# One encoder step on one Trainium2 core: the feed-forward's two products as seven block products each

## The chip, the core and the metric

The kernel runs on one core of one Trainium2 chip. Its engines work side by side and meet through semaphores: TensorE (PE; its weight loads are listed as PEld), VectorE (DVE), ScalarE (ACT), GpSimd (POOL) and SyncE (SP), which here issues every DMA from one queue, in program order. The metric is the device time of one execution in microseconds (us).

## The reference, cut to what matters

One step of a one-layer streaming encoder in float32 works on 1088 token rows (1024 of a prompt, 64 of a running stream). Token mixing and memory attention come first and are not changed. The last part is the feed-forward:

```
h = rms_norm(x, g_ffn_pre)                      # 1088 x 1024
y = jnp.square(jax.nn.relu(h @ w1)) @ w2        # w1 1024 x 4096, w2 4096 x 1024
x = x + rms_norm(y, g_ffn_post)
```

## The kernel before

Every large product works on operands that are split in two: `hi` is the value rounded to fp32r (ACT's copy), `lo` is the rest (a subtraction on POOL or DVE). A product is the sum of three matmul passes: hi by hi, lo by hi, hi by lo.

`feed_forward` starts behind a barrier of all engines, with the normed tokens in SBUF, transposed, as `hth` and `htl` (128 x 8 x 1088). The 4096 hidden features are 32 tiles of 128, two in a step, 16 steps. In a step PE runs `up(s)` and then `down(s - 1)`:

- `up`: for each of the two tiles `gemm_features` (line 190) runs 8 slices of the model dimension by 3 passes by 3 token blocks (384, 384 and 320 columns): 144 matmuls a step. Of the first two tiles, two of the three blocks are done ahead, in the stage before (`next_product`).
- `down`: `products` (line 2381) holds 128 tokens of the activated features as weights and streams 512 columns of `w2`. For each of the 8 prompt tiles and each half of the output that is 2 tiles by 3 passes; for the 64 stream rows 4 matmuls a half: 104 matmuls a step. DVE adds each half into `f_y` in SBUF (`add`, line 2296).

ACT takes the relu out of PSUM (line 2241), DVE squares (line 2280), ACT and DVE split the result (lines 2250 and 2287), all for the next `down`. Weights come through `WeightStream`: SP loads a tile of 512 KB into one of two `raw` buffers (line 145), ACT writes `hi` (line 153), POOL `lo` (line 159), into four slots. SP's load of a tile waits only until `hi` and `lo` of the tile two places before it are made (`load`, lines 139 and 140):

```
            sync.wait_ge(self.hi_done, g + off - 1)
            sync.wait_ge(self.lo_done, g + off - 1)
```

The middle 14 steps are a hardware loop (`every_step`, line 2183). At the end the last two `down` steps run token tile by token tile with the closing norm, the residual and the store (`Epilogue`, lines 1588 to 1628) behind each.

## Time and profile before

| | |
|---|---|
| median of 3 runs | 1651.49 us (1650.96 to 1653.11) |
| span of the profiled execution | 1647.7 us, 3.8 us below that median |
| PE busy | 1560.6 us, 95% of the span |
| mean granted clock of PE | 0.989 of 2.4 GHz |
| feed-forward | from 876 us to the end |

The profiled execution's own time is its span and some microseconds outside it; the runs' median is taken for the whole. A matmul in the profile is as long as its passage through the array, so lengths overlap: what one costs is the distance from its start to the next one's. A row of the timeline gives start, length, engine, line, operation, names (written<-read), shape and count; the bracket at its end is the idle time of the engine before it and what ended that. A group of instructions gives busy us and mean ns.

### The profile page before, as it was taken

The page shows a single profiled execution, that of the slowest core. Times are in us where ns is not written, and L with a number is a line of the kernel's source. Part 1 is how long each engine was busy: PE and PEld are TensorE (multiplying, and loading weights), DVE is VectorE, ACT ScalarE, POOL GpSimd, SP SyncE. Part 2 cuts the span into 40 slices and gives each one's busy share as a digit, 9 for nine tenths or more (in the row PEclk, how much of TensorE's full clock was granted, in tenths as well). Part 3 has the DMA queues.
Part 4 walks back from the last instruction along what each step waited for, and adds up shares of the span by engine and source line. Part 5 has one row for each costly group of instructions (what it writes and reads, how often), then busy time and mean ns, then how long its engine had stood idle before and what let it go on. Part 6 is the DMA issues. An engine that isn't in the chain of part 4 may idle for free. (4 is left out here: it accounts for less than half of the span.)

```text
span 1647.7 us, 23104 instructions
## 1 busy us (share of the span) xinstructions
PE 1560.6 (95%) x8411; PEld 1359.8 (83%) x8411; DVE 896.7 (54%) x1517; ACT 621.7 (38%) x1283; POOL 474.1 (29%) x328
## 2 busy tenths in 40 slices
PE   5988999999799989999899999999999999999997
PEld 4965999878566668898678888999888999988886
DVE  6248999998556565416474344333444333444436
ACT  6356576963667742326343121211212121111121
POOL 5223111128766342110224111221211222112133
PEclk9999999999899999999999999999999999999999
DMA  6212311121111044230432101111110111111106
GB/s 210 73 65 63 85 52 39 52 67 52 53 31 31 14 141 140 64 115 14 146 123 85 50 26 51 51 43 46 38 50 26 51 51 38 51 38 40 37 29 196
DMA packets 88199, 108.29 MB, mean 66 GB/s; under 512 B 6080, under 2 KB 65216, under 8 KB 88128
## 3 DMA queue, kind: packets, MB, share of 16 engines
q1 hardware_dynamic: 88128, 107.35, 21.0%
q8 instruction: 44, 0.72, 0.2%
q14 instruction: 27, 0.22, 0.0%
HBM read 88.05 MB, written 19.28 MB: 65 GB/s over the span
## 5 line engine op out<-in xcount | busy, mean ns | idle before, releaser
L159 POOL TENSOR_TENSOR w_lo_ring<-w_raw_ring,w_hi_ring 128x1024 fp32r<-128x1024 f32 (+1 forms) x97 | 235.4, 2435 | 771.4 <-ACT w_hi_ring L153 770.8
L2296 DVE TENSOR_TENSOR f_y<-f_y,ps 128x512 f32<-128x512 f32 x252 | 172.9, 686 | 210.6 <-PE ps L2381 210.6
L190 PE MATMUL ps<-hth,w_hi_ring 128*128 128x320 f32 (+3 forms) x1144 | 265.0, 331 | 6.1 <-POOL w_lo_ring L159 3.0
L190 PE MATMUL ps<-hth,w_lo_ring 128*128 128x320 f32 (+3 forms) x1144 | 264.4, 331 | 0.0
L190 PE MATMUL ps<-htl,w_hi_ring 128*128 128x320 f32 (+3 forms) x1144 | 263.9, 330 | 0.0
L2381 PE MATMUL ps<-w_hi_ring,f_fh 128*128 128x512 f32 x576 | 225.5, 395 | 4.3 <-DVE f_y L2296 2.7
L2381 PE MATMUL ps<-w_lo_ring,f_fh 128*128 128x512 f32 (+1 forms) x576 | 219.5, 390 | 0.0
L190 PEld LDWEIGHTS ps<-hth,w_hi_ring 128*128 128x128 f32 (+1 forms) x1144 | 197.9, 188 | 9.4 <-issue 7.5
L2381 PE MATMUL ps<-w_hi_ring,f_fl 128*128 128x512 f32 x512 | 199.6, 390 | 0.0
L190 PEld LDWEIGHTS ps<-hth,w_lo_ring 128*128 128x128 f32 (+1 forms) x1144 | 197.9, 188 | 0.7
L190 PEld LDWEIGHTS ps<-htl,w_hi_ring 128*128 128x128 f32 (+1 forms) x1144 | 197.4, 187 | 0.6
L153 ACT ACTIVATE w_hi_ring<-w_raw_ring 128x1024 fp32r<-128x1024 f32 (+1 forms) x91 | 94.5, 1054 | 240.4 <-PE ps L2381 225.7
L2280 DVE TENSOR_TENSOR f_sq<-f_relu 128x384 f32<-128x384 f32 (+1 forms) x96 | 62.1, 677 | 191.9 <-ACT f_relu L2241 191.8
L2241 ACT ACTIVATE f_relu<-ps 128x768 f32<-128x768 f32 x64 | 36.5, 623 | 281.0 <-PE ps L190 280.9
L2381 PEld LDWEIGHTS ps<-w_hi_ring,f_fh 128*128 128x128 f32 x576 | 108.1, 188 | 38.2 <-DVE f_y L2296 13.3
L2381 PEld LDWEIGHTS ps<-w_lo_ring,f_fh 128*128 128x128 f32 (+1 forms) x576 | 104.7, 182 | 24.0
L1083 DVE TENSOR_SCALAR_CACHE_REDUCE p_junk<-mask,p_cand 128x512 uint8<-128x512 f32 (+3 forms) x132 | 117.0, 943 | 12.3 <-DVE p_bits L1107 12.0
L2381 PEld LDWEIGHTS ps<-w_hi_ring,f_fl 128*128 128x128 f32 x512 | 96.1, 188 | 19.2
L1412 DVE CUSTOM_DVE_ANT_0 h_s<-ps,mask 128x128 f32<-128x128 f32 (+8 forms) x72 | 52.2, 725 | 58.7 <-PE ps L1437 58.2
L2287 DVE TENSOR_TENSOR f_fl<-f_sq,f_fh 128x384 fp32r<-128x384 f32 (+1 forms) x96 | 64.8, 704 | 21.8 <-ACT f_fh L2250 21.8
L886 ACT ACTIVATE p_act_junk<-mask,p_neg_t 128x384 int8<-128x384 int16 (+5 forms) x96 | 73.3, 772 | 7.2 <-DVE mask L1120 7.2
L2250 ACT ACTIVATE f_fh<-f_sq 128x1088 fp32r<-128x1088 f32 x32 | 35.7, 1115 | 80.7 <-DVE f_sq L2280 80.7
(260 smaller groups left out, 2563.0 us busy)
## 6 DMA issues: line engine op xcount, KB each, us to landing
w_raw_ring<-in_w SPq DMA_DIRECT2D x64, 512.0 KB, 3.8
w_raw_ring<-in_w_in SPq DMA_DIRECT2D x24, 512.0 KB, 3.8
n_xin<-in_x_prompt SPq DMA_DIRECT2D x8, 512.0 KB, 5.7
w_raw_ring<-in_w_o SPq DMA_DIRECT2D x8, 512.0 KB, 4.0
oe_x<-in_x_prompt SPq DMA_DIRECT2D x8, 512.0 KB, 4.7
x<-oe_new SPq DMA_DIRECT2D x8, 512.0 KB, 5.2
me_x<-x SPq DMA_DIRECT2D x8, 512.0 KB, 4.1
x<-me_new SPq DMA_DIRECT2D x8, 512.0 KB, 5.0
```

Of the source, the lines that this page charges most:

```text
L153: act.activation(self.hi[:, slot, 0:width], self.raw[:, g % 2, 0:width], ACT.Copy).then_inc(self.hi_done, 1)
L159: pool.tensor_tensor(self.lo[:, slot, 0:width], self.raw[:, g % 2, 0:width], self.hi[:, slot, 0:width].bitcast(F32), ALU.subtract).then_in ...
L190: last = pe.matmul(c.ps[0:width, bank + b, 0:size], part[:, slot, k * width:(k + 1) * width], x[:, k, o:o + size], start=(k == 0 and n == ...
L886: act.activation(act_junk[0:r, j % 2, 0:n], act_scores(j, low), ACT.Sign, bias=neg_t[0:r, now, j:j + 1], accum_out=sums[0:r, j:j + 1]).the ...
L1083: dve.tensor_scalar(junk[0:P, j % 2, 0:LIM[t]], score(t), cand[:, j:j + 1].bitcast(F32), None, op, ALU.add, accum_out=count[:, j:j + 1]).t ...
L1412: dve.tensor_tensor_reduce(out=s.rearrange("p (b n) -> p b n", b=n), in0=ps[0:r, 2 * (g % 2):2 * (g % 2) + n, 0:LIM[i] // n], in1=c.mask[0 ...
L2241: act.activation(dst, src, ACT.Relu).then_inc(relu_done, 1)
L2250: act.activation(fh[:, s % 2, j, 0:T], sq[:, :], ACT.Copy).then_inc(f_hi, 1)
L2280: dve.tensor_tensor(sq[:, n], relu[:, n], relu[:, n], ALU.mult).then_inc(sq_done, 1)
L2287: dve.tensor_tensor(out, sq[:, n], fh[:, s % 2, j, n].bitcast(F32), ALU.subtract).then_inc(f_lo, 1)
L2296: dve.tensor_tensor(out, out, ps[:, u % 2, :], ALU.add).then_inc(y_added, 1)
L2381: last = pe.matmul(dst, x, w, start=(start and i == 0), stop=(stop and i == len(mms) - 1))
```

## The change

Both products of the feed-forward are made by seven block products where a product of two-by-two blocks has eight (Strassen's way, in the form with shared sums).

**First product.** The tokens are halved (two times 544) and the model dimension is halved (two times 512), which gives four quarters of `hth`/`htl`. The features are halved too: step `s` takes tile `s` and tile `16 + s`. DVE forms four sums of quarters, T1 to T4, each 128 x 2176, ahead of the products (`t_sum`, `t_low`; ACT `t_high`). In each step POOL forms four sums of the blocks of `w1` (128 x 512; lines 2416 to 2425), ACT makes `hi` and POOL `lo` of seven operands (line 2408). PE runs seven products `up(s, i)`, i from 0 to 6, each 4 slices by 3 passes by 2 blocks of 272 columns, 24 matmuls (line 2753). Steps 1 to 15 go this way; step 0 is done plainly, as before (`plain`). Product 2 is added in PSUM to product 0; the other sums over the products are made by DVE as it takes them out of PSUM (`mix_first`, `mix_middle`, `mix_last`), and DVE then forms four sums D1 to D4 of the activated blocks (`combine`) for the second product.

**Through DRAM.** Of every step seven blocks of 128 x 512 (A11, A12, A22 and S1 to S4) are stored to a new DRAM tensor `hd` and loaded again for the second product. SP's program for step `s` is: store A11 when it is squared; the six other blocks, each when DVE has made it; then the two tiles of `w1` of step `s + 1`.

**Second product.** Seven products `down(i, j, t)` of 16 feature tiles, 4 token tiles and 3 passes of 512 columns, 1344 matmuls (line 2776), which accumulate in PSUM over the 16 feature tiles. The outputs leave PSUM once per product. `w2` is loaded whole into SBUF in 1 MB pieces; its sums are made by DVE (`w2_combine`), the activated operand's `lo` by DVE (`h_low`), `w2`'s `lo` by POOL. Operands go through a ring of 8 slots, two for each (i, j). The 64 stream rows are multiplied apart, in plain f32 (`side`, line 2762): 32 feature tiles by two halves of the output, the halves on separate groups of 64 output columns of the array.

**The rest.** Five of the nine token tiles are finished by the epilogue during the last product, four behind it. Semaphores of the early stages are freed and cleared for reuse, so an order row can name a semaphore by an older name (`n_sq_done` is `mix_done`, `n_x_in3` is `c11_sq`, `n_x_in0` is `op_sum`). The hardware loop is gone: all steps are written out.

```diff
+FOLD = DFF // P // 2
+HALF_T = T // 2
+BLOCK_T = HALF_T // 2
+HALF_D = D // 2
+HALF_P = SEQ // 2
...
+def up_tiles(c):
+    w1 = c.w1[0].rearrange("(k p) n -> p k n", p=P)
+    return [w1[:, :, f * P:(f + 1) * P] for s in range(FOLD) for f in (s, FOLD + s)]
...
+    def slot_of(o):
+        return (o + 4) % OPS
+    def wait_slot(eng, o):
+        if 4 <= o < OPS:
+            eng.wait_ge(plain_done, 2)
+        elif o >= OPS:
+            eng.wait_ge(op_used, o - OPS + 1)
...
+            def load_up(s):
+                sync.wait_ge(op_lo, op_at(s, 0))
+                for n in (2 * s, 2 * s + 1):
+                    sync.dma_start(c.w.raw[:, w1_raw(n), :].rearrange("p (k n) -> p k n", k=KD), up_tiles(c)[n]).then_inc(c.w.loaded[w1_raw(n)], 16)
...
+            def store_first(s):
+                if s:
+                    sync.wait_ge(c11_sq, s)
+                else:
+                    sync.wait_ge(plain_sq, 1)
+                store(s, "A11", hq[:, 0, 0:HALF_P])
+            def store_rest(s):
+                sync.wait_ge(mix_done, mix_at(s, "D3"))
+                store(s, "S3", mixed[:, 2, :])
+                if s:
+                    sync.wait_ge(mix_done, mix_at(s, "R21"))
+                else:
+                    sync.wait_ge(plain_sq, 2)
+                store(s, "A12", hq[:, 1, 0:HALF_P])
+                store(s, "A22", hq[:, 1, HALF_P:SEQ])
+                sync.wait_ge(mix_done, mix_at(s, "D1"))
+                store(s, "S1", mixed[:, 0, :])
+                sync.wait_ge(mix_done, mix_at(s, "D2"))
+                store(s, "S2", mixed[:, 1, :])
+                sync.wait_ge(mix_done, mix_at(s, "D4"))
+                store(s, "S4", mixed[:, 3, :])
...
+            def load_h(q):
+                i, j = q // NJ, q % NJ
+                if q >= 4:
+                    sync.wait_ge(h_lo, q - 3)
+                else:
+                    sync.wait_ge(op_lo, UP)
+                sync.wait_ge(h_out[H_OPS[i]], 16 * (j + 1))
+                sync.dma_start(raw[:, q % 4, :], h_at_dram(H_OPS[i], j)).then_inc(h_in[q % 4], 16)
+            store_first(0)
+            store_rest(0)
+            for s in range(1, FOLD):
+                if s >= 2:
+                    store_rest(s - 1)
+                    load_up(s)
+                if s == FOLD - 1:
+                    sync.wait_ge(op_used, op_at(s, 0) + 1)
+                    for b in range(2):
+                        load_w2("11", b)
+                        load_w2("12", b)
+                    for q in range(4):
+                        load_h(q)
+                store_first(s)
+            sync.wait_ge(op_used, op_at(FOLD - 1, 2) + 1)
+            for b in range(2, 4):
+                load_w2("11", b)
+                load_w2("12", b)
+            store_rest(FOLD - 1)
+            for q in range(4, DOWN):
+                if q in (4, 6, 8, 10):
+                    load_w2("22", (q - 4) // 2)
+                if q in (16, 18, 20, 22):
+                    load_w2("21", (q - 16) // 2)
+                if q == NJ * LAST + 4:
...
+            for s in range(1, FOLD):
+                def low(i):
+                    o = op_at(s, i)
+                    pool.wait_ge(op_hi, o + 1)
+                    pool.tensor_tensor(op_l[:, slot_of(o), :], op_raw(s, i), op_h[:, slot_of(o), :].bitcast(F32), ALU.subtract).then_inc(op_lo, 1)
+                low(0)
+                base = 4 * (s - 1)
+                w1_loaded(pool, 2 * s)
+                w1_loaded(pool, 2 * s + 1)
+                if s > 1:
+                    wait_slot(pool, op_at(s, 5))
+                pool.tensor_tensor(s1_raw(s), raw[:, 2 * w1_raw(2 * s + 1), :], raw[:, 2 * w1_raw(2 * s + 1) + 1, :], ALU.add).then_inc(op_sum, 1)
+                pool.wait_ge(op_sum, base + 1)
+                pool.tensor_tensor(op_raw(s, 3), s1_raw(s), raw[:, 2 * w1_raw(2 * s), :], ALU.subtract).then_inc(op_sum, 1)
+                pool.wait_ge(op_sum, base + 2)
+                pool.tensor_tensor(op_raw(s, 1), raw[:, 2 * w1_raw(2 * s) + 1, :], op_raw(s, 3), ALU.subtract).then_inc(op_sum, 1)
+                if s == 1:
+                    for i in (1, 2, 3):
+                        low(i)
+                wait_slot(pool, op_at(s, 4))
+                pool.tensor_tensor(op_raw(s, 4), raw[:, 2 * w1_raw(2 * s), :], raw[:, 2 * w1_raw(2 * s + 1), :], ALU.subtract).then_inc(op_sum, 1)
+                if s > 1:
+                    for i in (1, 2, 3):
+                        low(i)
+                for i in (4, 5, 6):
+                    low(i)
+            for q in range(DOWN):
+                o = q_op(q) + 1
+                pool.wait_ge(op_hi, o + 1)
+                pool.tensor_tensor(op_l[:, slot_of(o), :], w2_raw(q // NJ, q % NJ), op_h[:, slot_of(o), :].bitcast(F32), ALU.subtract).then_inc(op_lo, 1)
+                if q in END_AT:
+                    e.pool_step(pool, END_AT[q])
...
+            for s in range(2, FOLD):
+                for i in range(7):
+                    high(s, i)
+                first_copy(s)
+                c11(s)
...
+            def leave(s, i, out, x):
+                dve.wait_ge(op_used, op_at(s, i) + 1)
+                dve.tensor_tensor(split2(out), split2(x), room(s, X_OF[i]), ALU.add).then_inc(mix_done, 1)
+            def square(s, name, x):
+                dve.wait_ge(mix_done, mix_at(s, name))
+                dve.scalar_tensor_tensor(out=x, in0=x, scalar=0.0, in1=x, op0=ALU.max, op1=ALU.mult).then_inc(mix_done, 1)
+            def mix_first(s):
+                dve.wait_ge(first_done, s)
+                leave(s, 3, early[:], first[:])
+                dve.wait_ge(mix_done, mix_at(s, "V"))
+                if s == 1:
+                    dve.wait_ge(op_lo, op_at(1, 5) + 1)
+                leave(s, 1, late3[:], early[:])
+                dve.wait_ge(mix_done, mix_at(s, "W3"))
+                leave(s, 4, early[:], early[:])
+            def mix_middle(s):
+                dve.wait_ge(mix_done, mix_at(s, "U3"))
+                dve.wait_ge(h_out["A22"], 16 * s)
+                leave(s, 5, hq[:, 1, HALF_T:T], early[:])
+                leave(s, 5, hq[:, 0, HALF_T:T], late3[:])
+                square(s, "C22", hq[:, 1, HALF_T:T])
+                square(s, "C12", hq[:, 0, HALF_T:T])
+                dve.wait_ge(mix_done, mix_at(s, "R12"))
+                dve.wait_ge(c11_sq, s)
+                combine(s, "D3")
+            def mix_last(s):
+                dve.wait_ge(h_out["A12"], 16 * s)
+                leave(s, 6, hq[:, 1, 0:HALF_T], early[:])
+                square(s, "C21", hq[:, 1, 0:HALF_T])
+                dve.wait_ge(mix_done, mix_at(s, "R21"))
+                combine(s, "D1")
+                combine(s, "D2")
+                combine(s, "D4")
+                for j in range(2):
+                    dve.tensor_copy(hs[:, FOLD * j + s, :], hq[:, j, SEQ:T]).then_inc(mix_done, 1)
+            t_sum(0, t1r, quarter(c.hth, 0, 1), quarter(c.hth, 0, 0))
+            t_sum(1, t1r, t1r[:], quarter(c.htl, 0, 1), ALU.add)
+            t_sum(2, t1r, t1r[:], quarter(c.htl, 0, 0))
+            t_sum(3, t2r, quarter(c.hth, 1, 1), t1r[:])
+            t_sum(4, t2r, t2r[:], quarter(c.htl, 1, 1), ALU.add)
+            t_sum(5, t3r, t2r[:], quarter(c.hth, 0, 0))
+            t_sum(5, t4r, quarter(c.hth, 1, 0), t2r[:])
+            t_low(t2l, t2r, t2h, 1)
+            t_sum(6, t3r, t3r[:], quarter(c.htl, 0, 0))
+            t_low(t1l, t1r, t1h, 2)
+            t_low(t3l, t3r, t3h, 3)
+            t_sum(7, t4r, t4r[:], quarter(c.htl, 1, 0), ALU.add)
+            dve.wait_ge(plain_sq, 2)
+            for name in PLAIN_MIX:
...
+            def h_low(q):
+                o = q_op(q)
+                dve.wait_ge(op_hi, o + 1)
+                dve.tensor_tensor(op_l[:, slot_of(o), :], raw[:, q % 4, :], op_h[:, slot_of(o), :].bitcast(F32), ALU.subtract).then_inc(h_lo, 1)
+            def w2_combine(q):
+                i, j = q // NJ, q % NJ
+                if i == 1:
+                    dve.wait_ge(w2_in[j // 4], W2_LOADS["22"])
+                    dve.wait_ge(side_mm, 1 + j // 8)
+                    dve.tensor_tensor(w12[:, j, :], w12[:, j, :], w11[:, j, :], ALU.subtract).then_inc(w2_sum, 1)
+                    dve.wait_ge(w2_sum, 2 * j + 1)
+                    dve.tensor_tensor(w12[:, j, :], w22[:, j, :], w12[:, j, :], ALU.subtract).then_inc(w2_sum, 1)
+                elif i in W2_SUMS:
+                    o = q_op(q) + 1
+                    wait_slot(dve, o)
+                    dve.wait_ge(w2_sum, w2_sums(1, NJ - 1))
+                    a, b = {3: (w12, w11), 4: (w22, w12), 5: (w21, w12)}[i]
+                    dve.tensor_tensor(op_r[:, slot_of(o), :], a[:, j, :], b[:, j, :], ALU.subtract).then_inc(w2_sum, 1)
...
+            def up(s, i):
+                o = op_at(s, i)
+                if i == 0 and s > 1:
+                    pe.wait_ge(mix_done, mix_at(s - 1, "W3"))
+                elif i == 1 and s == 1:
...
+                if s == 1 and i in T_READY:
+                    pe.wait_ge(t_lo, T_READY[i])
+                pe.wait_ge(op_lo, o + 1)
+                out = room(s, X_OF[i])
+                xh, xl = X[i]
+                for k in range(4):
+                    n = slice(k * P, (k + 1) * P)
+                    for q, (w, x) in enumerate(((op_h, xh), (op_h, xl), (op_l, xh))):
+                        for b in range(2):
+                            last = pe.matmul(out[:, b, :], w[:, slot_of(o), n], x[:, k, BLOCK_T * b:BLOCK_T * b + BLOCK_T],
+                                             start=(i != 2 and k == 0 and q == 0), stop=(k == 3 and q == 2), skip_group_check=(i == 2))
+                last.then_inc(op_used, 1)
+            def side(files):
+                for f in files:
+                    for half in range(2):
+                        w = ((w11, w12), (w21, w22))[f // FOLD][half]
+                        last = pe.matmul(ps[DEC * half:DEC * half + DEC, SIDE_BANK, :], hs[:, f, :], w[:, f % FOLD, :], start=(f % FOLD == 0), stop=(f % FOLD == FOLD - 1))
+                last.then_inc(side_mm, 1)
+            def down_ready(i, j):
+                q = NJ * i + j
+                pe.wait_ge(h_lo, q + 1)
+                pe.wait_ge(op_lo, UP + q + 1)
...
+            def down(i, j, t):
+                o = q_op(NJ * i + j)
+                n = slice(t * P, t * P + P)
+                hh, hl, wh, wl = op_h[:, slot_of(o), n], op_l[:, slot_of(o), n], op_h[:, slot_of(o + 1), :], op_l[:, slot_of(o + 1), :]
+                for x, (a, b) in enumerate(((hh, wh), (hl, wh), (hh, wl))):
+                    last = pe.matmul(ps[:, 4 * (i % 2) + t, :], a, b, start=(i not in (2, 6) and j == 0 and x == 0), stop=(j == NJ - 1 and x == 2),
+                                     skip_group_check=(i in (2, 6)))
```

Where rows move: **SP, before**, in the loop body, from the second `w1` tile of a step to its second `w2` tile (`w_raw_ring` is the raw buffer):

```order
L145 ISA [waits w_lo_done,w_hi_done]
L145 DMA w_raw_ring_57<-in_w1 128x8x128
L139 REGISTER_ALU
L145 ISA [waits w_lo_done,w_hi_done]
L145 DMA w_raw_ring_57<-in_w2 128x1024
L139 REGISTER_ALU
L145 ISA [waits w_lo_done,w_hi_done]
L145 DMA w_raw_ring_57<-in_w2 128x1024
```

The waits are those of lines 139 and 140, on ACT's and POOL's splits alone.

**SP, now**, all of step 1 in the feed-forward, from the store of its A11 to the load of step 2's `w1` (`f_mixed` holds S1 to S4, `f_hq` the activated blocks):

```order
L2319 DMA hd<-f_hq_9411 128x512 [waits n_x_in3]
L2319 DMA hd<-f_mixed_9415 128x512 [waits n_sq_done]
L2319 DMA hd<-f_hq_9411 128x512 [waits n_sq_done]
L2319 DMA hd<-f_hq_9411 128x512
L2319 DMA hd<-f_mixed_9415 128x512 [waits n_sq_done] x3
L2316 DMA w_raw_ring_57<-in_w1 128x8x128 [waits f_op_lo]
L2316 DMA w_raw_ring_57<-in_w1 128x8x128
```

The two loads now stand behind seven stores; the last four waits ahead of them are on DVE's `mix_done`, and the last of those is D4 of the same step.

**POOL, now**, most of one step from the second on, behind the `lo` of operand 0 (`f_op_r` holds sums of `w1` blocks, `w_hi_ring` and `w_lo_ring` the operands):

```order
L2416 TENSOR_TENSOR f_op_r_9417<-w_raw_ring_57 128x512 [waits f_op_used,w_loaded0,w_loaded1]
L2418 TENSOR_TENSOR f_op_r_9417<-f_op_r_9417,w_raw_ring_57 128x512 [waits n_x_in0]
L2420 TENSOR_TENSOR f_op_r_9417<-w_raw_ring_57,f_op_r_9417 128x512 [waits n_x_in0]
L2425 TENSOR_TENSOR f_op_r_9417<-w_raw_ring_57 128x512 [waits f_op_used]
L2408 TENSOR_TENSOR w_lo_ring_59<-f_op_r_9417,w_hi_ring_58 128x512 [waits f_op_hi]
L2408 TENSOR_TENSOR w_lo_ring_59<-w_raw_ring_57,w_hi_ring_58 128x512 [waits f_op_hi]
L2408 TENSOR_TENSOR w_lo_ring_59<-f_op_r_9417,w_hi_ring_58 128x512 [waits f_op_hi] x3
L2408 TENSOR_TENSOR w_lo_ring_59<-w_raw_ring_57,w_hi_ring_58 128x512 [waits f_op_hi] x2
```

Before, POOL made two `lo` of 128 x 1024 for `w1` and two for `w2` in a step; now four sums stand ahead of the `lo` of operand 1, the fifth row. The last row covers operand 6 and operand 0 of the next step.

**DVE, now**, the start of the feed-forward (`f_t1r` to `f_t4r` are the sums, `f_t2l`, `f_t1l`, `f_t3l` the `lo` parts):

```order
L2556 TENSOR_TENSOR f_t1r_9409<-hth_55 128x2176
L2556 TENSOR_TENSOR f_t1r_9409<-f_t1r_9409,htl_56 128x2176 [waits f_t_raw] x2
L2556 TENSOR_TENSOR f_t2r_9407<-hth_55,f_t1r_9409 128x2176 [waits f_t_raw]
L2556 TENSOR_TENSOR f_t2r_9407<-f_t2r_9407,htl_56 128x2176 [waits f_t_raw]
L2556 TENSOR_TENSOR f_t3r_9408<-f_t2r_9407,hth_55 128x2176 [waits f_t_raw]
L2556 TENSOR_TENSOR f_t4r_9410<-hth_55,f_t2r_9407 128x2176 [waits f_t_raw]
L2560 TENSOR_TENSOR f_t2l_9400<-f_t2r_9407,f_t2h_9399 128x2176 [waits f_t_hi]
L2556 TENSOR_TENSOR f_t3r_9408<-f_t3r_9408,htl_56 128x2176 [waits f_t_raw]
L2560 TENSOR_TENSOR f_t1l_9404<-f_t1r_9409,f_t1h_9403 128x2176 [waits f_t_hi]
L2560 TENSOR_TENSOR f_t3l_9402<-f_t3r_9408,f_t3h_9401 128x2176 [waits f_t_hi]
L2556 TENSOR_TENSOR f_t4r_9410<-f_t4r_9410,htl_56 128x2176 [waits f_t_raw]
```

None of these was there before; the `lo` of T4 follows after four small sums of step 0.

## Rows read from the trace of the kernel before

**Rows 1.** The profile's head: the span, and TensorE's (PE) busy time, share and instructions

```profile
span 1647.7 us, 23104 instructions
...
PE 1560.6 (95%) x8411; PEld 1359.8 (83%) x8411; DVE 896.7 (54%) x1517; ACT 621.7 (38%) x1283; POOL 474.1 (29%) x328
```

**Rows 2.** Three stretches: PE, PEld, DVE, ACT, POOL busy us (count), PEclk, DMA share, GB/s

```profile
912.00:936.38 24.38, 24.20 (x106) 19.14 (x106) 15.23 (x24) 3.20 (x4) 2.40 (x1) 1.00 0.07 22
936.38:960.37 23.99, 23.99 (x146) 23.99 (x145) 4.56 (x8) 5.21 (x6) 7.23 (x3) 1.00 0.23 66
1600.00:1647.70 47.70, 37.47 (x166) 30.69 (x164) 31.86 (x27) 10.36 (x18) 15.80 (x18) 0.94 0.55 171
```

**Rows 3.** PE's timeline (start us, length us): 320-column matmuls, then 512-column ones, at full clock

```profile
876.47 0.31 PE L190 MATMUL ps<-hth,w_lo_ring 128*128 128x320 f32 x1
...
882.19 0.31 PE L190 MATMUL ps<-hth,w_lo_ring 128*128 128x320 f32 x1
...
920.71 0.39 PE L2381 MATMUL ps<-w_hi_ring,f_fh 128*128 128x512 f32 x1
...
924.11 0.39 PE L2381 MATMUL ps<-w_hi_ring,f_fh 128*128 128x512 f32 x1
```

**Rows 4.** PE's timeline after idle time, and the stretch behind it (columns of Rows 2)

```profile
808.07 0.50 PE L204 MATMUL ps<-cat_w_hi,hth 128*128 128x512 f32 x1 [4.03 <-DVE me_new L1619]
...
809.00:812.40 3.40, 3.40 (x10) 2.62 (x9) 2.72 (x3) 1.15 (x2) 1.69 (x2) 0.50 0.52 136
```

**Rows 5.** PE's timeline: 256-column f32 matmuls, 64 output columns each, then 128 output columns

```profile
447.14 1.08 PE L1510 MATMUL ps<-h_pt,h_v 128*64 128x256 f32 x8
...
749.10 1.99 PE L2051 MATMUL ps<-m_k,m_q 128*128 128x256 f32 x8 [0.34 <-ACT m_q L1930]
```

**Rows 6.** Groups by line: shapes, count | busy us, mean ns | idle before

```profile
L2296 DVE TENSOR_TENSOR f_y<-f_y,ps 128x512 f32<-128x512 f32 x252 | 172.9, 686 | 210.6 <-PE ps L2381 210.6
L1619 DVE SCALAR_TENSOR_TENSOR fe_new<-f_y,fe_rs,fe_g 128x1024 f32<-128x1024 f32 x8 | 10.2, 1279 | 0.8 <-POOL fe_rs L1605 0.8
L1628 DVE TENSOR_TENSOR fe_new<-fe_new,fe_x 128x1024 f32<-128x1024 f32 x8 | 9.8, 1224 | 0.3
L159 POOL TENSOR_TENSOR w_lo_ring<-w_raw_ring,w_hi_ring 128x1024 fp32r<-128x1024 f32 x62 | 149.8, 2428 | 559.6 <-ACT w_hi_ring L153 559.6
L153 ACT ACTIVATE w_hi_ring<-w_raw_ring 128x1024 fp32r<-128x1024 f32 x62 | 64.1, 1058 | 225.7 <-PE ps L2381 225.7
...
L159 POOL TENSOR_TENSOR w_lo_ring<-w_raw_ring,w_hi_ring 128x576 fp32r<-128x576 f32 x1 | 1.4, 1436 | 13.8 <-ACT w_hi_ring L153 13.8
```

**Rows 7.** Timelines of POOL and DVE where they overlap (start us, length us)

```profile
950.73 2.47 POOL L159 TENSOR_TENSOR w_lo_ring<-w_raw_ring,w_hi_ring 128x1024 fp32r<-128x1024 f32 x1 [8.25 <-ACT w_hi_ring L153]
...
952.11 1.50 DVE L2287 TENSOR_TENSOR f_fl<-f_sq,f_fh 128x384 fp32r<-128x384 f32 x1 [1.18 <-ACT f_fh L2250]
...
1634.58 1.22 DVE L1628 TENSOR_TENSOR fe_new<-fe_new,fe_x 128x1024 f32<-128x1024 f32 x1
...
1634.62 1.24 POOL L1603 TENSOR_SCALAR fe_ms<-fe_ss 128x1 f32<-128x1 f32 x1 [3.57 <-ACT fe_junk L1596]
```

**Rows 8.** DMAs: SP's issues in time, then by line (KB each, median us to landing)

```profile
710.36 0.38 SPq L1891 DMA_DIRECT2D m_kn<-o_mkp  x1
...
712.86 0.71 SPq L1895 DMA_DIRECT2D m_v<-in_cache_mem_v  x1
...
w_raw_ring<-in_w SPq DMA_DIRECT2D x64, 512.0 KB, 3.8
m_kn<-o_mkp SPq DMA_DIRECT2D x1, 512.0 KB, 4.0
m_v<-in_cache_mem_v SPq DMA_DIRECT2D x1, 512.0 KB, 9.2
```

**Rows 9.** PE's timeline: the feed-forward's first matmul, and the kernel's last

```profile
876.11 0.38 PE L190 MATMUL ps<-hth,w_hi_ring 128*128 128x320 f32 x1 [0.45 <-PEq L1887]
...
1637.08 0.39 PE L2381 MATMUL ps<-w_lo_ring,f_fh 128*128 128x512 f32 x1
```

584 lines of the change are left out of this document (366 added, 218 removed).

## The prediction

> **What bounds the kernel now.** I read the profile's head first: TensorE (PE) is busy for 1560.6 of 1647.7 us, 95% [rows 1]. The busy times by stretch then show what a step of the feed-forward is: 24.38 us for a down step, with 24.20 us of PE in it, and 23.99 us for an up step, all of it PE [rows 2]. Both at granted clock 1.00; POOL is busy 2.4 and 7.2 us in them, ACT 3.2 and 5.2, DVE 15.2 and 4.6. So this stage is bound by the number of columns that PE streams, and nothing else is near. Only the tail differs: from 1600 us on PE works 37.47 of 47.70 us [rows 2], since the epilogue holds it up.
>
> A length in PE's timeline is a passage, so I take distances from start to start. From 876.47 to 882.19 us there are 39 steps from one 320-column matmul to the next, 0.1467 us each; from 920.71 to 924.11 there are 15 of 512 columns, 0.2267 us each [rows 3]. The difference is 0.080 us for 192 columns, that is 2.4 GHz, and a rest of 0.0133 us for each matmul. A 272-column matmul then costs 0.1467 - 48 x 0.000417 = 0.1267 us; it lies outside the two widths, 48 columns below the nearer.
>
> **What the change saves on PE.** An up step goes from 23.99 us to 7 products of 24 matmuls, 24 x 0.1267 = 3.04 us each, 21.3 us. The down steps, 16 x 104 matmuls of 0.2267 us = 377 us, become 1344 x 0.2267 = 304.7 us and the stream rows' own matmuls. Those are 64 products in plain f32. Such a product is two instructions: eight of 256 columns with all 128 output columns take 1.99 us, or 0.229 us a step; eight with 64 output columns, on both halves of the array in turn, take 1.08 us, or 0.100 us a step [rows 5]. I take the second row, since `side` alternates the halves in the same way: 128 instructions of 512 columns at 2 x 0.107 us, 27.3 us; without sharing it would be 54.6 us. So if PE never waited, the stage would lose about 40 + 45 us.
>
> **Where the path goes instead.** PE's first product of step s + 1 waits for operand 0 of that step (`op_lo`), which needs `w1` of that step, and its load stands in SP's queue behind the store of S4 of step s, thus behind DVE's D4 of step s. D4 needs A21, which comes from product 6, the last of step s. So no part of step s + 1 can start before step s is over on PE and on DVE. Before, the load waited for two splits only. `raw` has no room for a tile ahead, and four tiles are loaded in the stage before, so this holds for steps 2 to 15, 14 times. The circle, counted from the end of product 6:
>
> 1. DVE to D4: 4.6 us. Behind product 5 DVE has two takings from PSUM of 544 elements, two squares and D3; behind product 6 one taking, one square, D1, D2 and D4. A taking of 512 costs 686 ns, so 544 some 0.72 us; the 1024-wide square form costs 1279 ns and the sum 1224 ns [rows 6], for 544 and 512 some 0.75 and 0.69 us. That is 3.6 + 3.5 us and some 0.5 us of handing over, less the 3.04 us of product 6 that lie beside it.
> 2. SP to the second `w1` tile: 6.2 us. A 512 KB tile lands 3.8 us after its issue in the median; of six 512 KB transfers issued within 2.5 us the first lands after 4.0 us at 714.4 and the last after 9.2 us at 722.1 [rows 8], 1.5 us apart. Issuing S4 costs SP 0.4 us, the five stores just before hold the first tile up a little (4.6 us after D4), the second follows at 6.2.
> 3. ACT's `hi` of operand 0 takes half of 1058 ns and a little, 0.6 us; POOL's 512-wide op lies below 1436 ns for 576 and above half of 2428 ns [rows 6], 1.30 us. `lo` of operand 0 is ready 6.7 us after D4. PE runs product 0 from there, beside step 4.
> 4. POOL makes four sums before the `lo` of operand 1: 5 x 1.30 and handing over, 13.5 us after D4. Product 0 is done by then, so this sets the start of product 1. Later operands come every 1.35 us, against products of 3.04 us, and never hold PE again.
> 5. Products 1 to 6: 18.3 us.
>
> Together 4.6 + 13.5 + 18.3 = 36.4 us. PE is idle for some 11 us in each circle. After 4.03 us idle the granted clock reads 0.50 in the stretch behind, 3.40 us of PE work at half rate [rows 4]. Product 0 at half rate takes about 5.5 us and still ends before 13.5 us, so it is hidden; I add 0.6 us for what is left of it in product 1. **A step takes 37 us**, against 23.99 us.
>
> The Trainium skill, page "TensorE: Matmul & The Clock Gate", section "HAM oscillation — how this bites in real kernels", speaks against a change of this kind: idle time between bursts of matmuls throttles the array again, so every burst starts slow. Rows 4 agree for one gap. By that rule the sum stays where it is as long as only product 0 is slow; that it is more than product 0 is a rival below.
>
> Bounds for a step: 34.2 us (DVE 4.0, tiles at 4.0 and 5.5, POOL 1.21, no clock loss) to 41.7 us (DVE 5.5, stores in the way so that the second tile lands at 7.5, POOL 1.5, 1.5 us of clock).
>
> **Step 1 and the start.** The stage begins at 876 us [rows 9]. DVE has 12 sums of 2176 elements, by the 1224 ns of 1024 some 2.42 us each, and 4 small ones, 32 us before T4 is ready. POOL has 11 ops of 1.3 us at the same time. A DVE sum of two SBUF operands that starts while POOL works took 1.50 us, and ended 0.41 us behind POOL's op; a POOL op on 128 single numbers took 1.24 us and ended with the DVE sum that ran beside it [rows 7]. So the two exclude each other and, if all eleven alternate, T4 is ready after 46 us; I take 43, near that end, since both directions are seen. Then DVE still has steps of 2.2 + 3.6 + 3.5 us: D4 of step 1 comes 52 us after the start (bounds 41 and 56).
>
> **Second product.** PE starts it 4.6 us before D4 of step 15. SP issues 8 MB of `w2` and the first four blocks of `hd` in step 15, but blocks 4 and on stand behind its six stores: I allow 2 us. In one (i, j) PE takes 12 x 0.2267 = 2.72 us. DVE and POOL, excluding each other, need 0.69 + 1.30 us there; in product 1 two sums more, 3.37 us; in products 3 to 5 one more, 2.68 us; in product 6 the epilogue of five tiles. The four places of the ring hide most; I charge 6 us (0 to 25). ACT's two copies of 0.6 us fit. So 304.7 + 27.3 + 2 + 6 = 340 us.
>
> **Tail.** From the last matmul at 1637.08 to the span's end are 10.6 us [rows 9]. Now four tiles leave in the end, with 3.7 us of DVE each, but PE is no longer held up by nine: 9 us.
>
> **The sum.** 876 + 52 + 14 x 37 - 4.6 + 340 + 9 = 1790 us of span. The runs' median of 1651.49 lies 3.8 us over the profiled span of 1647.7; I add the same: **1794 us**, 143 us or 8.6% slower. Everything before the stage stays as it is; clearing the semaphores lies beside other work of POOL there.
>
> **The rivals.**
> - *The load hides* (chance 0.05; the other side). If the tiles of step s + 1 were in `raw` before product 6 ended, PE would run 21.3 us a step and POOL's 14.3 us would fit below: 14 x 15.7 = 220 us less, 1574 us. It decides where a step falls below (1651 - 1276) / 14 = 26.8 us; all but the 14 steps is 1276 us. Against it: one queue in program order, and D4 at its end.
> - *DVE and POOL bound the second product* (0.17): all their excess shows, 10 us in product 1, some 3 in products 3 to 5, 7 in product 6, so 14 us on top of the forecast, 1808 us. For it: 3.37 against 2.72 us. Against it: the ring's lead.
> - *The stream rows don't share the array* (0.10): 27 us more, 1821 us. For it: the moving widths are double those of rows 5.
> - *The clock stays low through the step* (0.06): products 1 to 6 at half rate cost 2.5 us more each, 15 us a step, 2004 us. Against it: in rows 4 the clock comes back while PE works on without a pause.
>
> **How the numbers follow.** The forecast has the rest, 0.62. Its own range is 1742 to 1850: 14 steps between 34.2 and 41.7 us give -39 and +66 us, step 1 -11 and +4, and not all ends meet. The range 1742 to 1862 takes in the second and third rival and leaves out the first, the last and the far end of the forecast, together under 0.2. A measurement can tell 0.2%, 3.3 us, from no change. Faster by more than that has 0.04, within it 0.01, both from the first rival; slower has 0.95.
>
> **What would show it.** In the profile of the changed kernel: an idle time of PE ahead of each step's first product, ended by POOL's `lo` (line 2408), and a short one ahead of the second product; SP's loads of line 2316 issued right behind D4 (line 2576); 37 us from one step to the next; a matmul of 272 columns every 0.127 us; half clock in product 0. It would be wrong if the `w1` loads were issued while PE still works on the step before, or if a step took under 34 us.

## The result, and the profile after

The changed kernel takes 1805.61 us (median of 4 runs, 1801.82 to 1808.95); the kernel before, beside it, 1652.30 us (4 runs). The ratio is 1.093 (95% interval 1.0908 to 1.0952): 9.3% slower. Forecast: 1794 us, between 1742 and 1862.

The page's head, and two of its rows of busy tenths in 40 slices of the span:

```profile
span 1800.1 us, 23315 instructions
...
PE 1510.8 (84%) x8579; PEld 1306.7 (73%) x8579; DVE 956.8 (53%) x1479; ACT 723.5 (40%) x1517; POOL 699.8 (39%) x542
...
PE   5988999997998999989756756676567689999996
...
PEclk9999999998999999999978887888788899999998
```

PE has 50 us less to do than before [rows 1], and the span is 152 us longer: the change does save PE work, and loses more in waits. The digits say where: tenths 5 to 7 in the slices of the first product, 9 in most of the second.

The groups by line, PE, costliest rows of `up` and the row of `side` (shapes, count | busy us, mean ns | idle before, releasers):

```profile
L2753 PE MATMUL ps<-hth,w_hi_ring 128*128 128x272 f32 x360 | 91.4, 341 | 194.0 <-POOL w_lo_ring L2408 186.6 <-ACT f_first L2475 7.3
...
L2762 PE MATMUL ps<-f_w,f_hs 128*64 128x512 f32 x128 | 28.1, 594 | 0.0
```

PE stood still for 194.0 us ahead of products of `up`, 186.6 of them for a `lo` of POOL. How long a step is, and the clock in it, show PE's timeline (the first matmul of steps 2 and 15) and the busy times by stretch (columns as in [rows 2]), once for the 13 steps and twice within one:

```profile
940.14 0.79 PE L2753 MATMUL ps<-hth,w_hi_ring 128*128 128x272 f32 x2 [12.63 <-POOL w_lo_ring L2408]
...
1412.81 0.79 PE L2753 MATMUL ps<-hth,w_hi_ring 128*128 128x272 f32 x2 [11.70 <-POOL w_lo_ring L2408]
```

```profile
940.14:1412.81 472.67, 306.25 (x2185) 301.03 (x2185) 118.49 (x195) 73.46 (x130) 178.69 (x144) 0.83 0.26 80
...
1077.31:1090.96 13.65, 5.69 (x24) 5.49 (x24) 0.60 (x3) 2.48 (x5) 6.94 (x6) 0.50 0.49 143
1090.96:1113.10 22.14, 18.39 (x145) 18.11 (x144) 7.92 (x12) 3.18 (x6) 6.82 (x6) 1.00 0.09 32
```

472.67 / 13 = 36.36 us a step, with 23.6 us of PE in it. One such step in the timeline of all engines (weight loads and the further matmuls left out):

```profile
1060.00 1.29 POOL L2408 TENSOR_TENSOR w_lo_ring<-w_raw_ring,w_hi_ring 128x512 fp32r<-128x512 f32 x1
...
1073.11 0.41 PE L2753 MATMUL ps<-f_t4h,w_lo_ring 128*128 128x272 f32 x2
...
1073.92 0.71 DVE L2581 TENSOR_TENSOR f_hq<-f_early,ps 128x544 f32<-128x544 f32 x1
...
1076.25 1.80 SPq L2319 DMA_DIRECT2D hd<-f_mixed  x3
1077.01 0.69 DVE L2576 TENSOR_TENSOR f_mixed<-f_hq,f_mixed 128x512 f32<-128x512 f32 x1
...
1078.10 1.33 SPq L2316 DMA_DIRECT2D w_raw_ring<-in_w  x2
1083.15 0.63 ACT L2451 ACTIVATE w_hi_ring<-w_raw_ring 128x512 fp32r<-128x512 f32 x1 [20.31 <-DMA w_raw_ring<-in_w]
1083.86 1.26 POOL L2408 TENSOR_TENSOR w_lo_ring<-w_raw_ring,w_hi_ring 128x512 fp32r<-128x512 f32 x1 [22.56 <-ACT w_hi_ring L2451]
...
1085.27 0.79 PE L2753 MATMUL ps<-hth,w_hi_ring 128*128 128x272 f32 x2 [11.75 <-POOL w_lo_ring L2408]
...
1089.04 1.29 POOL L2425 TENSOR_TENSOR f_op_r<-w_raw_ring 128x512 f32<-128x512 f32 x1
...
1090.27 1.29 POOL L2408 TENSOR_TENSOR w_lo_ring<-f_op_r,w_hi_ring 128x512 fp32r<-128x512 f32 x1
...
1091.70 0.49 PE L2753 MATMUL ps<-hth,w_hi_ring 128*128 128x272 f32 x2 [0.66 <-POOL w_lo_ring L2408]
```

Read it from the top. The `raw` buffers are free at 1061.3, when the `lo` of the last operand is made. PE's last product ends at 1073.5, D4 at 1077.70, and only then, at 1078.10, does SP issue the loads: POOL, which has nothing else to do, has waited 22.56 us for them.

The start of the stage on DVE (a sum alone, a sum beside POOL, the last `lo`, D4 of step 1), and the second product on PE (its first matmul, the two longest stops, its last matmul):

```profile
875.07 2.42 DVE L2556 TENSOR_TENSOR f_t1r<-hth 128x2176 f32<-128x2176 f32 x1 [3.31 <-PEq L1895]
...
884.40 3.40 DVE L2556 TENSOR_TENSOR f_t2r<-hth,f_t1r 128x2176 f32<-128x2176 f32 x1
...
921.13 2.42 DVE L2560 TENSOR_TENSOR f_t4l<-f_t4r,f_t4h 128x2176 fp32r<-128x2176 f32 x1 [3.37 <-ACT f_t4h L2468]
...
932.10 0.69 DVE L2576 TENSOR_TENSOR f_mixed<-f_hq,f_mixed 128x512 f32<-128x512 f32 x1
```

```profile
1437.35 0.39 PE L2776 MATMUL ps<-w_hi_ring 128*128 128x512 f32 x1
...
1443.41 0.80 PE L2776 MATMUL ps<-w_hi_ring 128*128 128x512 f32 x1 [4.53 <-DVE f_hq L2581]
...
1776.68 0.77 PE L2776 MATMUL ps<-w_hi_ring 128*128 128x512 f32 x1 [5.64 <-DVE w_lo_ring L2647]
...
1789.22 0.39 PE L2776 MATMUL ps<-w_lo_ring,w_hi_ring 128*128 128x512 f32 x1
```

### The profile page after: what moved, and what is told of

It reads as the page before. It is cut to its first block, busy times and chain, and to the rows that moved or that the text cites. A ratio compares the mean times of both kernels' runs of the same rounds, so it can differ in the third digit from the quotient of the medians.

```text
span 1800.1 us, 23315 instructions
## 1 busy us (share of the span) xinstructions
PE 1510.8 (84%) x8579; PEld 1306.7 (73%) x8579; DVE 956.8 (53%) x1479; ACT 723.5 (40%) x1517; POOL 699.8 (39%) x542
## 4 chain that ended last, share of the span: by engine, by line
PE 27%; DVE 9%; POOL 6%; DMA 6%; issue 2%; SPq 1%; ACT 0%; DVEq 0%; POOLq 0%; ACTq 0%
PE ps L2776 15%; PE ps L2753 11%; DMA w_raw_ring<-in_w 5%; DVE f_hq L2581 2%; POOL w_lo_ring L2408 2%; PE ps L2762 2%; DVE f_hq L2585 1%; DMA w_raw_ring<-hd 1%; POOL f_op_r L2418 1%; POOL f_op_r L2420 1%; POOL f_op_r L2425 1%; POOL f_op_r L2416 1%; DVE f_mixed L2573 1%; DVE f_mixed L2570 1%; DVE f_mixed L2576 1%
## 5 line engine op out<-in xcount | busy, mean ns | idle before, releaser
L2753 PE MATMUL ps<-hth,w_hi_ring 128*128 128x272 f32 x360 | 91.4, 341 | 194.0 <-POOL w_lo_ring L2408 186.6
L2776 PE MATMUL ps<-w_hi_ring 128*128 128x512 f32 x448 | 177.1, 395 | 13.2 <-DVE w_lo_ring L2647 5.6
L2776 PE MATMUL ps<-w_hi_ring,w_lo_ring 128*128 128x512 f32 x448 | 176.1, 393 | 0.0
L2776 PE MATMUL ps<-w_lo_ring,w_hi_ring 128*128 128x512 f32 x448 | 175.9, 393 | 0.0
L160 POOL TENSOR_TENSOR w_lo_ring<-w_raw_ring,w_hi_ring 128x1024 fp32r<-128x1024 f32 (+1 forms) x35 | 84.7, 2424 | 211.5 <-ACT w_hi_ring L154 211.0
L2451 ACT ACTIVATE w_hi_ring<-w_raw_ring 128x512 fp32r<-128x512 f32 x45 | 27.9, 620 | 283.7 <-DMA w_raw_ring<-in_w 279.7
L2434 POOL TENSOR_TENSOR w_lo_ring<-f_w,w_hi_ring 128x512 fp32r<-128x512 f32 x64 | 93.6, 1469 | 102.2 <-ACT w_hi_ring L2516 102.0
L2510 ACT ACTIVATE w_hi_ring<-w_raw_ring 128x512 fp32r<-128x512 f32 x112 | 70.5, 629 | 155.5 <-PE ps L2776 119.7
L191 PE MATMUL ps<-hth,w_hi_ring 128*128 128x384 f32 (+4 forms) x424 | 106.2, 336 | 2.6 <-PEq L422 1.6
L191 PE MATMUL ps<-htl,w_hi_ring 128*128 128x384 f32 (+4 forms) x424 | 105.0, 333 | 0.0
L191 PE MATMUL ps<-hth,w_lo_ring 128*128 128x384 f32 (+4 forms) x424 | 104.9, 333 | 0.0
```

What stands on the lines that cost most here:

```text
L160: pool.tensor_tensor(self.lo[:, slot, 0:width], self.raw[:, g % 2, 0:width], self.hi[:, slot, 0:width].bitcast(F32), ALU.subtract).then_in ...
L191: last = pe.matmul(c.ps[0:width, bank + b, 0:size], part[:, slot, k * width:(k + 1) * width], x[:, k, o:o + size], start=(k == 0 and n == ...
L2434: pool.tensor_tensor(op_l[:, slot_of(o), :], w2_raw(q // NJ, q % NJ), op_h[:, slot_of(o), :].bitcast(F32), ALU.subtract).then_inc(op_lo, 1)
L2451: act.activation(op_h[:, slot_of(o), :], op_raw(s, i), ACT.Copy).then_inc(op_hi, 1)
L2510: act.activation(op_h[:, slot_of(o), :], raw[:, q % 4, :], ACT.Copy).then_inc(op_hi, 1)
L2753: last = pe.matmul(out[:, b, :], w[:, slot_of(o), n], x[:, k, BLOCK_T * b:BLOCK_T * b + BLOCK_T], start=(i != 2 and k == 0 and q == 0), st ...
```

## The experiments

All ratios are to the kernel before, run on the same chip beside each; a step is the distance between two steps' first matmuls on PE, or between the same stop in two steps. Line numbers of edited kernels are shifted by a few.

### 1. The loads ahead of the stores

```diff
                 if s >= 2:
-                    store_rest(s - 1)
                     load_up(s)
+                    store_rest(s - 1)
```

> The one edit: on SP's queue the two W1 loads of the next step stand ahead of the six stores of this step's mixed hidden rows, instead of behind the last of them. Theory (the loads come late because they are queued behind a store that waits for D4, 4.2 us after the step's last product): the loads are then released by the low part of the step's last operand, at 1055 us of the trace where the step's last product ends at 1073, so tiles, high and low parts are ready some 8 us before the products need them. A step becomes its seven products, 7 x 3.0 us = 21.0 to 21.4 us for the 36.36 us measured, 14 times: 1805.6 - 14 x 15.0 = 1595 us, range 1585 to 1615, and the profile shows no idle PE time of 11 us between steps and a granted clock near 1. Rival A (POOL and DVE hold each other off, and it is their work and not the release that sets the step): the 13.7 us of POOL and 9.1 us of DVE of a step, if they never overlap, make a step of 22.9 us: 1617 us. Rival B (the circle is closed by another chain, products that wait for the squares of the step before, or stores that the loads now hold up): the step stays above 30 us and the time above 1715 us.

Measured: 1626.92 us, 0.9845 (0.9828 to 0.9861), 179 us less than the change and 1.6% less than the kernel before. So the queue's order made the kernel slow. (The buffer's release that the expectation puts at 1055 us is the `lo` of operand 2; that of the last operand ends at 1061.3, as shown above.) But the time lies 12 us over the theory's range: PE stops once a step ahead of product 1, and twelve steps, 966.18 to 1241.88 us, take 22.98 us each, not 21. That is rival A's 22.9 us, so the number alone speaks for DVE and POOL holding each other off. The timeline of one step says something else:

```profile
1141.56 0.63 ACT L2451 ACTIVATE w_hi_ring<-w_raw_ring 128x512 fp32r<-128x512 f32 x1 [4.99 <-DMA w_raw_ring<-in_w]
...
1142.27 1.28 POOL L2408 TENSOR_TENSOR w_lo_ring<-w_raw_ring,w_hi_ring 128x512 fp32r<-128x512 f32 x1 [5.37 <-ACT w_hi_ring L2451]
...
1148.51 1.67 DVE L2568 TENSOR_TENSOR f_mixed<-f_hq 128x512 f32<-128x512 f32 x1
...
1149.60 1.72 POOL L2408 TENSOR_TENSOR w_lo_ring<-f_op_r,w_hi_ring 128x512 fp32r<-128x512 f32 x1
...
1151.47 0.49 PE L2753 MATMUL ps<-hth,w_hi_ring 128*128 128x272 f32 x2 [1.19 <-POOL w_lo_ring L2408]
...
1158.10 1.28 POOL L2408 TENSOR_TENSOR w_lo_ring<-w_raw_ring,w_hi_ring 128x512 fp32r<-128x512 f32 x1
...
1159.47 1.38 SPq L2316 DMA_DIRECT2D w_raw_ring<-in_w  x2
```

POOL is idle for 5.37 us in the step, until the tile is there, then works to 1159.38, and 0.09 us later the next loads go out: a second circle, buffer, load, POOL, buffer, of 22.5 us. (The store of A11 ahead of them, which waits for its square, goes out at 1159.11, so it is nearly as late. In ten of the twelve steps the loads go out 0.03 to 0.13 us behind the release of the buffer, so it is the release that holds them; in the other two the store does, for some 2 us.) Seven of the twelve steps take 22.3 to 22.6 us, as this circle has it; four of 23.8 to 24.3 us pull the mean up. Experiment 4 decides between the circle and rival A.

### 2. The loads two waits earlier

```diff
                 store(s, "A22", hq[:, 1, HALF_P:SEQ])
+                if 1 <= s < FOLD - 1:
+                    load_up(s + 1)
                 sync.wait_ge(mix_done, mix_at(s, "D1"))
```

(The call in the loop over the steps goes.)

> The one edit: the two W1 loads stand on SP's queue behind the stores of the plain blocks (A12, A22) and ahead of the stores of S1, S2 and S4, so that they no longer wait for D1, D2 and D4 but for the square before them. Theory (the circle of a step is a sum in which the release of the load counts in full): the release moves from 1077.70 to 1075.4 us in the step shown, 2.3 us, and the loads may land up to 1 us sooner with three stores fewer ahead of them: 2.3 to 3.3 us a step, 32 to 46 us in all, 1760 to 1774 us, the step 33.1 to 34.1 us. Rival (the loads' landing is set by the transfers around them and not by their issue, since the three stores now run beside them): under 1 us a step, above 1790 us.

Measured: 1781.52 us, 1.0791 (1.0772 to 1.0809), 24 us less than the change, short of the 32 to 46 expected. SP's queue shows why:

```profile
1067.78 0.32 SPq L2319 DMA_DIRECT2D hd<-f_mixed  x1
1069.17 0.80 SPq L2319 DMA_DIRECT2D hd<-f_hq  x2
1070.01 1.20 SPq L2316 DMA_DIRECT2D w_raw_ring<-in_w  x2
1071.26 2.36 SPq L2319 DMA_DIRECT2D hd<-f_mixed  x3
```

From the store of S3 to the load are 2.23 us, where the change had 1078.10 - 1074.03 = 4.07: the loads moved by 1.84 us, since the two stores ahead take SP 0.8 us to issue, which the expectation forgot. The step measures 34.41 us (939.47 to 1386.74 us, 13 steps), 1.95 less. The release counts in full, as the circle says; three stores fewer ahead gave next to nothing.

### 3. The fourth sum later

```diff
-                if s == 1:
-                    for i in (1, 2, 3):
-                        low(i)
+                for i in (1, 2, 3):
+                    low(i)
                 wait_slot(pool, op_at(s, 4))
...
-                for i in range(7):
+                for i in range(4):
                     high(s, i)
                 first_copy(s)
+                for i in range(4, 7):
+                    high(s, i)
                 c11(s)
```

> The one edit: the loads stay behind D4; POOL makes the low parts of operands 1 to 3 ahead of its fourth sum, not behind it, in every step as it did in the first, and ACT makes its copy for product 2 ahead of the high parts of operands 4 to 6, so that it isn't held behind the sum that is now late. Theory (four sums stand between product 0 and the low part of operand 1, and product 1 waits for that): the low part comes 1.3 us sooner, but product 0, at half clock, ends only 0.66 us before product 1 began, so 0.66 us a step are gained: 14 x 0.66 = 9 us, 1796 us, range 1790 to 1801; the idle time of 0.66 us ahead of product 1 is gone. Rival (product 0 at half clock is what holds product 1, the sums are hidden): no change, 1805 us.

Measured: 1798.88 us, 1.0891 (1.0872 to 1.0909), 6.7 us less; a step is 35.89 us (942.13 to 1408.64 us, 13 steps), 0.47 less, for the 0.66 expected. Product 0 begins at 1085.27 us in the step looked at, as in the one shown of the change; the `lo` of operand 1 now starts at 1089.81 us for 1090.27, and PE still waits 0.58 us for it:

```profile
1089.10 0.63 ACT L2447 ACTIVATE w_hi_ring<-f_op_r 128x512 fp32r<-128x512 f32 x1 [5.32 <-POOL f_op_r L2420]
1089.81 1.28 POOL L2408 TENSOR_TENSOR w_lo_ring<-f_op_r,w_hi_ring 128x512 fp32r<-128x512 f32 x1 [0.74 <-ACT w_hi_ring L2447]
...
1091.24 0.49 PE L2751 MATMUL ps<-hth,w_hi_ring 128*128 128x272 f32 x2 [0.58 <-POOL w_lo_ring L2408]
```

With the sum gone ACT's `hi` of that operand is late next: POOL waits 0.74 us for it. So the sums did hold product 1, and of the 1.3 us of one only 0.5 came through. It is so in every step: product 1 starts 6.40 to 6.44 us behind product 0 in the changed kernel and 5.96 to 5.98 us here, each time behind a wait for POOL's `lo`. The 0.66 us that the expectation took as its limit was one of the shortest of these waits (0.64 to 1.73 us in the changed kernel), so its 9 us came near the 6.7 by a limit that was not the one that held.

### 4. Each tile as soon as its own half is free

```diff
-            def load_up(s):
+            def load_up(s, half):
-                sync.wait_ge(op_lo, op_at(s, 0))
-                for n in (2 * s, 2 * s + 1):
+                if half == 0:
+                    sync.wait_ge(op_sum, 4 * (s - 1))
+                    sync.wait_ge(op_lo, op_at(s - 1, 3))
+                else:
+                    sync.wait_ge(op_lo, op_at(s, 0))
+                for n in (2 * s + half, ):
...
                 store(s, "A22", hq[:, 1, HALF_P:SEQ])
+                if 1 <= s < FOLD - 2:
+                    load_up(s + 2, 0)
...
                 if s >= 2:
                     store_rest(s - 1)
-                    load_up(s)
+                else:
+                    load_up(2, 0)
+                if s < FOLD - 1:
+                    load_up(s + 1, 1)
```

> Loads ahead of the stores gave 1626.9 us and a step of 23.0 us, not the 21.0 of its products: POOL works without a break for 17.1 us from the first low part to the last (1142.3 to 1159.4), the W1 loads of the next step go out as that ends (1159.47), and the first is in a high part 5 us later, so that POOL waits 5.4 us once a step and product 1 waits 1.2 to 1.7 us for a low part. The edit: each of the two W1 tiles is loaded as soon as its own half of the buffer is free, the first behind the low part of operand 2 (some 6 us sooner), the second as before but ahead of the store of C11. Theory (the circle is now buffer, load, POOL, buffer: 17.1 + 5.4 = 22.5 us): the low part of operand 0 (1.3 us) and the high part ahead of it (0.6) run beside the second load, so the circle shortens by 1.9 us to 20.6 us, under the 21.0 us of the products; the step falls to 21.0 to 21.4 us: 14 x 1.7 = 24 us, 1603 us, range 1597 to 1610. Rival (DVE and POOL never work side by side, 9.1 + 13.7 = 22.9 us of both a step, which is what the step measures): the loads' time is not in the sum, no change, 1627 us.

Measured: 1605.28 us, 0.9731 (0.9714 to 0.9747), against the 1603 us of the theory. The busy times of the 14 steps (from step 2's first matmul to the last of step 15 and the six that follow it), and one step's POOL and SP:

```profile
936.67:1231.20 294.53, 294.47 (x2328) 293.95 (x2328) 211.50 (x203) 76.57 (x133) 228.41 (x148) 0.99 0.45 144
```

```profile
1141.35 1.29 POOL L2425 TENSOR_TENSOR f_op_r<-w_raw_ring 128x512 f32<-128x512 f32 x1 [2.44 <-DMA w_raw_ring<-in_w]
...
1152.07 0.40 SPq L2320 DMA_DIRECT2D w_raw_ring<-in_w  x1
...
1157.42 0.38 SPq L2320 DMA_DIRECT2D w_raw_ring<-in_w  x1
```

PE is busy for 294.47 of 294.53 us, at most 21.0 us a step, and waits for nothing. DVE's and POOL's work was not touched; so it was the load's place in the circle and not their sum that made experiment 1's 22.98 us, and its agreement with rival A was chance. (The second load also went ahead of A11's store, which the expectation calls the store of C11; what that alone is worth was not tried.)

### 5. The first rows ahead of half of W2

(On top of experiment 4.)

```diff
-                    for b in range(2):
-                        load_w2("11", b)
-                        load_w2("12", b)
+                    load_w2("11", 0)
+                    load_w2("12", 0)
                     for q in range(4):
                         load_h(q)
+                    load_w2("11", 1)
+                    load_w2("12", 1)
```

> As the kernel with split loads, and one edit more: the first four loads of activated rows stand ahead of the second pair of W2 tiles (1 MB each) on SP's queue, not behind it. In the kernel with the loads ahead of the stores those rows, issued at 1250.3, landed at 1263.3 behind 4 MB of W2, and PE stood still from 1260.2 to 1266.0 and from 1268.9 to 1272.9, at half clock from 1264.5 to 1278.1. Theory (the rows are late since the four W2 tiles ahead of them take the DMA engines): the rows land some 5 to 6 us sooner, both stalls (5.8 and 4.0 us) and the half clock's loss (13.6 us at half, 6.8 us) shrink or go: 8 to 16 us less than the kernel with split loads alone. Rival (DVE, which must leave the last products first, sets the start of the second product): under 3 us less.

Measured: 1606.13 us, 0.9725 (0.9709 to 0.9741): no change against experiment 4. The gain came and was given back. Experiment 4 has stops of 7.28, 4.05 and 1.71 us at the change of products, 13.0 in all; now they are 1.58, 5.32 and 7.89 us, 14.8 in all, and the DMA engines are full (the DMA share, second from the end of the stretch):

```profile
1235.12 0.47 PE L2786 MATMUL ps<-w_hi_ring 128*128 128x512 f32 x1 [1.58 <-DVE f_hq L2591]
...
1242.07 0.80 PE L2786 MATMUL ps<-w_hi_ring 128*128 128x512 f32 x1 [5.32 <-DVE f_hq L2591]
...
1261.29 0.77 PE L2786 MATMUL ps<-w_hi_ring 128*128 128x512 f32 x1 [7.89 <-POOL w_lo_ring L2444]
```

```profile
1230.00:1260.00 30.00, 16.50 (x77) 13.30 (x75) 13.14 (x17) 5.64 (x11) 6.06 (x5) 0.87 1.05 393
```

### 6. Less of W2 ahead of the rows

(On top of experiment 5.)

```diff
                     load_w2("11", 0)
-                    load_w2("12", 0)
                     for q in range(4):
                         load_h(q)
                     load_w2("11", 1)
-                    load_w2("12", 1)
...
-                if q in (4, 6, 8, 10):
-                    load_w2("22", (q - 4) // 2)
-                if q in (16, 18, 20, 22):
-                    load_w2("21", (q - 16) // 2)
+                if q in (5, 7, 9, 11):
+                    load_w2("12", (q - 5) // 2)
+                if q in (12, 14, 16, 18):
+                    load_w2("22", (q - 12) // 2)
+                if q in (20, 22, 24, 26):
+                    load_w2("21", (q - 20) // 2)
...
-    SIDE_AFTER = {(0, 6): range(0, 8), (0, 13): range(8, 16), (4, 12): range(16, 32)}
+    SIDE_AFTER = {(0, 11): range(0, 8), (0, 14): range(8, 16), (4, 12): range(16, 32)}
```

(The loads of W11's other two tiles lose their W12 partners too, and the waits follow the new order.)

> With the first rows ahead of the second pair of W2 tiles the second product began 3.4 us sooner, but a new stall of 7.9 us came at its fourth block (1253.4 to 1261.3 us), and the time stayed: the rows of that block waited in their turn behind W2 tiles and stores, at a DMA share of 1.05 and 393 GB/s from 1230 to 1260. The edit on top of it: only the first quarter of W2 (W11, which the first product reads) is loaded ahead of the rows; W12, W22 and W21 follow between the rows of later blocks (blocks 5 to 11, 12 to 18, 20 to 26), and the sample rows' work with W12 is done behind blocks 11 and 14 for 6 and 13. The work is the same. Theory (the DMA engines are the bound at the change of products: 8 MB of W2 ahead of the rows is 21 us at 390 GB/s, where the products leave 11): 4 MB less ahead of the rows, 10 us; the stall of 7.9 us goes, and the half clock after it (10.2 us, 5 us lost): 10 to 14 us less, 1592 to 1596 us. Rival (each such wait is followed by another, since DVE's and ACT's work per block sets the pace there): within 4 us of 1606.

Measured: 1592.95 us, 0.9654 (0.9638 to 0.967), within the theory's range. One stop is left at the change of products, and PE works 26.45 of the 30 us in which it worked 16.50:

```profile
1234.08 0.79 PE L2785 MATMUL ps<-w_hi_ring 128*128 128x512 f32 x1 [3.55 <-DVE f_hq L2590]
```

```profile
1230.00:1260.00 30.00, 26.45 (x106) 21.32 (x105) 14.71 (x20) 9.01 (x16) 12.99 (x9) 0.89 1.03 378
```

So transfers bound the change of products, not work per block. This version does the same work in another order and is 3.5% faster than the kernel before.

## Why the prediction was right, step by step

The mechanism was right: the order of one queue ties step s + 1 to the end of step s, and experiment 1, which undoes just that, gives back 179 us, more than the 153 us that the change cost. The forecast was 11.6 us short, and its terms were off in both directions, so part of its closeness is luck: had the steps not been charged 9 us too much, it would have been some 21 us short.

- **DVE to D4**: 4.2 us (1073.5 to 1077.70), 4.6 predicted.
- **Tiles**: loads issued 0.4 us behind D4; ACT starts on the first tile 5.45 us behind D4, 4.6 predicted. The two land 5.0 and 6.2 us after their issue; over the 28 loads of steps 2 to 15 the median is 5.6 us, where the kernel before had 3.8 [rows 8]. Two go out within 0.5 us behind three stores. Experiment 2 put three stores fewer ahead and the median stayed at 5.6; in experiment 4 the loads go out one at a time, and it is 4.6. So the pair is the likelier cause of a part; it was not tried apart.
- **POOL**: 1.26 to 1.32 us an operation, 1.30 predicted. Product 1 starts 14.0 us behind D4, 13.5 predicted; the tile is late by more than that.
- **Products**: 272 columns every 0.125 us, 0.1267 predicted; six products some 18 us, 18.3 predicted.
- **Clock**: granted 0.50 from 1077.31 to 1090.96, with 5.69 us of PE in it, product 0 and no more, as forecast. It costs the path nothing: the clock is back at 1.00 when product 1 starts, and PE has by then been idle for 0.64 to 1.73 us in each of the 14 steps, for POOL's `lo`. The 0.6 us a step that the prediction charged for it is not there. All through the first product the page's clock row stands at 7 to 8 tenths; without the gaps, in experiment 4, the clock is 0.99. The rule of the Trainium skill that the prediction weighed (page "TensorE: Matmul & The Clock Gate", section "HAM oscillation — how this bites in real kernels"), that a gap slows the burst behind it, agrees, and left the sum where it was.
- **Step**: 36.36 us for 37, 14 x 0.64 = 9 us too much. The other three terms make 4.2 + 14.0 + 18.1 us for 4.6 + 13.5 + 18.3, the same sum, so what was too much is the clock's 0.6 us.
- **Start**: D4 of step 1 ends at 932.8 us; 876 + 52 = 928 was said. This step was mis-sized, and not by the holding off: the twelve large sums and four small ones that were counted ended at 917.8 us, 42.7 us after DVE began, where 43 were charged (eleven of DVE's large sums took 3.37 to 3.51 us, for the 2.42 us of one alone). Left out were a wait of 3.37 us for ACT's `hi` of T4 and the thirteenth large sum, T4's own `lo`, 2.42 us. T4 was ready at 923.5, 48 us after DVE began, beyond the bound of 46.
- **Second product**: it began at 1437.35 us, 1441.4 forecast, and its last matmul started at 1789.22, so it took 352 us and not 340. This step failed most. The waits sum to 13.2 us (4.53, 1.41, 1.6 and 5.64) where 2 + 6 were charged. Behind the two longest the clock is at half again, for 9.8 us of PE work, some 5 us lost, which the sum left out; the rest, some 2 us, is PE's own work. The prediction charged DVE and POOL all through the product; there PE worked for 235.40 of 237.00 us, all but the stop of 1.6, as the third of these stretches shows:

```profile
1443.41:1449.41 6.00, 6.00 (x14) 4.74 (x15) 3.58 (x7) 0.00 (x0) 0.00 (x0) 0.50 1.03 379
1776.68:1780.50 3.82, 3.82 (x9) 3.05 (x10) 0.00 (x0) 0.00 (x0) 0.00 (x0) 0.51 0.23 90
1503.00:1740.00 237.00, 235.40 (x1040) 187.41 (x1040) 140.63 (x165) 102.67 (x168) 112.60 (x82) 1.00 0.34 97
```

  The two longest stops lie at the ends. The product's third block of tokens needs the PSUM banks that DVE empties last, behind two squares and D3, which took 5.2 us there beside POOL and 2.0 us in a step before. At the other end DVE makes the `lo` parts behind the epilogue's fifth tile, the stream rows, which holds DVE from 1768.75 to 1773.5 us; one of its two operations took 3.56 us. Both are read from the trace; no experiment took them away.
- **Tail**: 10.7 us for 9. The median of the runs lies 5.5 us over the profiled span, 3.8 assumed.

Together -4.0 to the start of the second product, +12.1, +1.7 and +1.7: 11.5 us.

The rivals. *The load hides* is what experiments 1 and 4 made true by another order. Its 21.3 us a step was right (21.0), its 1574 us was not: experiment 4 took 1605, mostly since its second product ran from about 1230 to 1591 us, 361 us for 340, with the stops of 13.0 us at its start that experiments 5 and 6 work on and 7.0 us near its end. *DVE and POOL bound the second product* fell for products 1 and 3 to 5 with the 235.40 of 237.00 us; its 7 us in product 6 came in part, as the stop of 5.64 us behind the epilogue. *The stream rows don't share the array* fell with 28.1 us of busy time for the 128 instructions of line 2762; 27.3 were predicted, 54.6 by the rival. *The clock stays low* fell with the 1.00 from 1090.96 on.

DVE and POOL do hold each other off, row by row. Experiment 1's timeline has DVE's D3 at 1.67 us beside a POOL operation of 1.72 us, where the changed kernel has 0.69 and 1.29 for the same two; takings from PSUM, with one operand in SBUF, keep their 0.72 us beside POOL, and a square takes 1.30 us in the mean for 0.72. The Trainium skill, page "SBUF — State Buffer", section "Who interferes with whom", says just that: DVE with two SBUF inputs contends with GpSimd's reads, with at most one it does not. These runs agree. By the rows alone the rival of experiment 1 counted too much: of DVE's work in a step only three squares and four sums have two operands in SBUF, 3 x 0.72 + 4 x 0.69 = 4.9 us. With POOL's eleven operations of 1.29 us that makes a step of 19.1 us and not 22.9, under the 21.0 us of the products (an estimate from these rows).

## What to carry to other kernels

Where one queue carries both the results of a step and the loads of the next, look what each entry waits for: a load whose buffer has long been free still waits for every store ahead of it, and this order alone was worth 179 us here. When a wait is taken out, work out the next circle (buffer, load, operand, buffer) before trusting the sum of the work, and test a number that agrees with two theories. At a change of stages, give a full DMA queue its loads in the order in which they are needed: moving one ahead (experiment 5) only moves the stop; taking bytes out of its way (experiment 6) removes it.

## What the runs showed that was not expected

- The page's busy time holds the time in which an operation is held off: POOL's work of a step is 11 x 1.29 = 14.2 us, but experiment 4 shows 228.41 us in 14 steps, 16.3 us each, and DVE 15.1 us where the changed kernel has 118.49 / 13 = 9.1.
- DVE's two copies of 64 columns took 0.29 us together in the changed kernel, and 1.1 us each in the mean in experiment 1, where POOL works beside them; 1.28 us, the median there, is as long as an operation of POOL.
